# Two attention loops: other places in TensorE's order for the mixing products, and a later value copy

**Profile.** One profiled execution on the slowest core, in us unless ns is written; L12 is line 12 of the kernel. 1 busy time (PEld: TensorE's weight loads), 2 busy tenths in 40 slices (PEclk: granted clock), 3 DMA queues, 4 the chain that ended last, 5 costly groups with the idle time before them and its releaser, 6 DMA issues.

```text
span 1259.4 us, 19239 instructions
## 1 busy us (share of the span) xinstructions
PE 1244.9 (99%) x7192; PEld 1003.7 (80%) x7192; DVE 702.1 (56%) x1486; ACT 672.4 (53%) x1278; POOL 370.2 (29%) x191
## 2 busy tenths in 40 slices
PE   9999999999999999999999999999999999999998
PEld 8777777778877777689676888888988888888887
DVE  6766667775575766565798546684662121221223
ACT  6766666675437676635567886753542242331331
POOL 0000000004310000054487774123255344353450
PEclk9999999999999999999999999999999999999999
DMA  5322243343332322253222022331363233232232
GB/s 204 107 67 85 84 158 126 119 134 117 100 90 97 101 84 85 83 184 92 68 84 84 18 68 69 117 135 50 102 217 116 71 115 101 84 109 92 84 100 68
DMA packets 38411, 128.11 MB, mean 102 GB/s; under 512 B 4640, under 2 KB 7584, under 8 KB 38320
## 3 DMA queue, kind: packets, MB, share of 16 engines
q1 hardware_dynamic: 35792, 121.91, 30.3%
q10 hardware_dynamic: 2528, 4.98, 1.1%
HBM read 123.43 MB, written 2.13 MB: 100 GB/s over the span
## 4 chain that ended last, share of the span: by engine, by line
PE 80%; ACT 6%; issue 6%; DVE 5%; DMA 1%; POOL 1%; ACTq 0%; DVEq 0%; SPq 0%; POOLq 0%
PE G L868 19%; PE G L870 19%; PE G L869 19%; ACT scr L1249 2%; PE S L1708 2%; PE S L995 2%; PE O L1056 2%; DVE wL L2456 1%; PE T L1035 1%; ACT wH L1953 1%; DMA w<-weights_dram 1%; PE S L1726 1%; PE N L1078 1%; PE G L840 1%; PE G L841 1%
## 5 line engine op out<-in xcount | busy, mean ns | idle before, releaser
L498 POOL TENSOR_TENSOR wL<-w,wH 128x1024 fp32r<-128x1024 f32 x119 | 290.2, 2443 | 831.1 <-ACT wH L1953 831.0
L868 PE MATMUL G<-hi,wH 128*128 128x512 f32 x1208 | 487.1, 403 | 0.5 <-DVE xT L963 0.4
L870 PE MATMUL G<-hi,wL 128*128 128x512 f32 x1208 | 472.5, 391 | 0.0
L869 PE MATMUL G<-lo,wH 128*128 128x512 f32 x1208 | 472.1, 391 | 0.0
L868 PEld LDWEIGHTS G<-hi,wH 128*128 128x128 f32 x1208 | 227.6, 188 | 56.6 <-issue 9.7
L1953 ACT ACTIVATE wH<-w 128x1024 fp32r<-128x1024 f32 x170 | 179.2, 1055 | 170.6 <-PE G L870 111.3
L870 PEld LDWEIGHTS G<-hi,wL 128*128 128x128 f32 x1208 | 227.3, 188 | 49.9
L869 PEld LDWEIGHTS G<-lo,wH 128*128 128x128 f32 x1208 | 228.0, 189 | 44.8 <-issue 1.2
L965 DVE SCALAR_TENSOR_TENSOR xT<-G,modT,xT 128x512 f32<-128x512 f32 x34 | 25.5, 751 | 124.9 <-PE G L870 124.9
L2456 DVE TENSOR_TENSOR wL<-w,wH 128x1024 fp32r<-128x1024 f32 x51 | 62.3, 1222 | 42.3 <-ACT wH L1953 41.5
L2428 ACT ACTIVATE tmp<-G 128x512 f32<-128x512 f32 x31 | 18.6, 600 | 119.7 <-PE G L870 116.1
(11 more groups left out here) (461 smaller groups left out, 1923.9 us busy)
## 6 DMA issues: line engine op xcount, KB each, us to landing
w<-weights_dram SPq DMA_DIRECT2D x170, 512.0 KB, 3.6
adaw<-ada_dram SPq DMA_DIRECT2D x43, 512.0 KB, 4.3
kd<-c_dram ACTq DMA_DIRECT2D x8, 512.0 KB, 3.7
cbias<-ada_dram SPq DMA_DIRECT2D x5, 512.0 KB, 4.3
xT<-x_dram SPq DMA_DIRECT2D x4, 512.0 KB, 8.0
out_dram<-xT SPq DMA_DIRECT2D x8, 256.0 KB, 2.6
scr<-ca_dram SPq DMA_DIRECT2D x2, 512.0 KB, 4.9
kd<-cbias SPq DMA_DIRECT2D x8, 128.0 KB, 3.2
```

Of the source, the lines that this page charges most:

```text
L498: g.tensor_tensor(wL[:, u.slot], w32[:, u.slot % 2], wH[:, u.slot].bitcast(f32), ALU.subtract).then_inc(w_lo, 1)
L868: mm(home[:, :], whi, H[:, k, :], start=(k == first), stop=False)
L869: mm(home[:, :], whi, L[:, k, :], start=False, stop=False)
L870: last = mm(home[:, :], wlo, H[:, k, :], start=False, stop=(k == final))
```

**Starting point.**

- Median of the runs: 1260.44 us
- The profiled execution's own time (its span): 1259.4 us
- TensorE products busy (PE): 1244.9 us, 99%, 7192 instructions
- TensorE weight loads busy (PEld, beside the products): 1003.7 us, 80%
- VectorE busy (DVE): 702.1 us, 56%
- ScalarE busy (ACT): 672.4 us, 53%
- GpSimd busy (POOL): 370.2 us, 29%
- Granted TensorE clock: 9 tenths or more in all 40 slices

**Computes.**

```python
# attention A: causal, with forget gates; blocks of 128 queries
logits = einsum('bqhd,bkhd->bhqk', qi, k) * scale + ci[..., :, None] - c_k[..., None, :]
p = softmax(where(causal, logits, -inf))
o = einsum('bhqk,bkhd->bqhd', p, v)
h = h + (o * silu(gate)) @ w_out_a
# attention B: window of 128, 4 shared key and value heads, a sink per head
probs = softmax(concat([logits, sink]))[..., :-1]
o = einsum('bnhgqk,bnkhd->bnqhgd', probs, v_band)
h = h + (o * silu(gate)) @ w_out_b
```

**Patch.** In attention A the mixing of round 0 moves from in front of the sums and the first half of the third projection to behind them, next to the scores of round 2. The mixing of round 2 and the spread leave the end of a pass: the mixing stands in the next pass right before the scores of round 0, the spread right behind them, and the value transposes come directly behind the second half of the gate projection. The last pass keeps both at its end. In attention B the mixing of round 1 moves behind the first half of the gate projection, next to the scores of round 1, and the spread behind those scores. On VectorE the value copy of A moves behind the logits of round 0 and gets a wait for the mixing that still reads `vp`.

```diff
--- before.py
+++ after.py
@@ -1471,7 +1471,11 @@
                 more = n < 7
                 if more:
                     gemm_a(n + 1, 0, FIRST if n else range(2, 4))
+                if n:
+                    mix_a(pe, n - 1, 2)
                 scores_a(pe, n, 0)
+                if n:
+                    spread_a(pe, n - 1)
                 if more:
                     gemm_a(n + 1, 0, SECOND)
                     gemm_a(n + 1, 1, FIRST)
@@ -1483,10 +1487,10 @@
                     gemm_a(n + 1, 1, SECOND)
                 else:
                     gemm_az(n, SECOND)
-                mix_a(pe, n, 0)
                 if more:
                     sum_parts_a(pe, n + 1, 0, mark("a_gated", n) if n else mark("a_sum1_taken", 1))
                     gemm_a(n + 1, 2, FIRST)
+                mix_a(pe, n, 0)
                 scores_a(pe, n, 2)
                 turn_a(pe, n, 1)
                 if more:
@@ -1500,12 +1504,11 @@
                 turn_a(pe, n, 2)
                 if more:
                     gemm_az(n, SECOND)
+                    turn_v(n + 1)
                 else:
                     output_a(0, range(4, 7))
-                mix_a(pe, n, 2)
-                spread_a(pe, n)
-                if more:
-                    turn_v(n + 1)
+                    mix_a(pe, n, 2)
+                    spread_a(pe, n)
             output_a(1, range(7))
             output_a(2, range(7))
             for n in range(3):
@@ -1602,11 +1605,12 @@
                     gemm_q(n + 1, SECOND)
                 if n == 7:
                     gemm_z(n, range(4, 6))
+                gemm_z(n, range(6, KT) if n == 7 else range(6) if n == 0 else FIRST)
                 if n:
                     mix_b(pe, n - 1, 1)
+                scores_b(pe, n, 1)
+                if n:
                     spread_b(pe, n - 1)
-                gemm_z(n, range(6, KT) if n == 7 else range(6) if n == 0 else FIRST)
-                scores_b(pe, n, 1)
                 turn_b(pe, n, 0, 0)
                 if n < 7:
                     sums_q(pe, n + 1)
@@ -2531,12 +2535,13 @@
                 more = n < 7
                 if n:
                     scale_a(dve, n - 1, 3)
-                dve.wait_ge(sem("a_vturn"), n + 1)
-                v.tensor_copy(vp[:, :, :], T[0][:, :].rearrange("p (q d) -> p q d", q=NQ)).then_inc(sem("a_v"), 1)
                 split_a(3 + 4 * n)
                 if n:
                     silu_vector_1(dve, "a", n - 1, zraw[:, :], th[:, :])
                 logits_a(dve, n, 0)
+                dve.wait_ge(sem("a_vturn"), n + 1)
+                wait(dve, sem("a_o"), 3 * n)
+                v.tensor_copy(vp[:, :, :], T[0][:, :].rearrange("p (q d) -> p q d", q=NQ)).then_inc(sem("a_v"), 1)
                 if n:
                     silu_vector_2(dve, "a", n - 1, zraw[:, :], th[:, :], mark("a_gated", n - 1))
                     gate_a(dve, link, n - 1)
```

**Outcome.** Change in run time: +0.28%.

The changed kernel takes 1263.82 us (median of 7 runs, 1262.88 to 1265.2) beside 1260.44 us before (7 runs, 1259.88 to 1261.51): a ratio of 1.0028, 95% interval 1.0018 to 1.0037, or 3.5 us slower by the ratio (the two medians differ by 3.4). The profiled execution itself took 1264.58 us over a span of 1262.8 us; before, the span was 1259.4 us.

What follows compares the result with a forecast made beforehand. TensorE was taken to bound the kernel, so only order costs could be gained: A's first mixing 0.8 to 1.4 us, third 0.3, B 0.3 to 0.6, summed as about 2.1, giving 1258.4 us, range 1256.2 to 1260.4.

Steps and rivals of the forecast that it cites:

- What bounds the kernel: Whole kernel: TensorE bounds it, busy 1244.9 of 1259.4 us, almost without a gap in the two attention loops.
- a block of small products alone between wide ones: Lone mixing block between projection products: 0.09 us more entering, 0.11 more leaving, about 0.20 us per excursion.
- The sum for attention A: First mixing: seven excursions saved, 1.4 us at most, or 0.8; third mixing: 0 to 0.09 us each, 0.3 in all.
- The sum for attention B: One excursion less in seven passes, but a new operand-kind change between spread and transposes: gain 0.3 to 0.6 us.
- The sum itself: Total gain over attention A and B, stated as about 2.1 us.
- In B the spread is just in time, and what follows barely moves: Attention B: spread ends about 478.50, VectorE's second gating product began at 478.61; ScalarE's rounding and weight copy barely move.
- The rival of the prediction: Attention B: late spread shifts ScalarE's work, mixing waits 0.5 us in each of seven passes, 1261.8 us; no separate chance.
- Waits in A: Attention A: gating has several us of slack; value copy is needed only a score block and 24 wide products later.

**Why the prediction was wrong.**

The prediction was 1258.4 us, range 1256.2 to 1260.4, with 6% for slower; measured were 1263.82 us. **The main cause: in attention B the change put the spread of the softmax shares behind the next scores, and VectorE's gating waits for that spread. In the last pass this costs 4.29 us (the gating product waits 4.33 us there), and in the passes before it 1.43 us, against 2.80 us that attention A gains.** With the spread of the last pass alone put back in front of the scores the kernel took 0.9989 of the time before, where the full change took 1.0028; with it in front in all passes it took 0.9984, and VectorE waited for no spread; in its trace the 1.43 us were back as well.

- **What bounds the kernel, and that a block of small products alone between wide ones costs TensorE about 0.20 us for leaving the wide products and coming back:** right. TensorE was busy 99% before and after. In attention A each of seven passes became 0.40 us shorter.
- **The sum for attention A, 0.8 to 1.4 us for the mixing of round 0 and about 0.3 for that of round 2:** right in mechanism, too small. By the starts of the same wide products on either side of each place in a pass, round 0 gave back 0.22 us (1.23 less 1.01) and round 2 0.18 us (1.87 less 1.69) per pass. The mis-sized term is that of round 2: I counted the places at which TensorE leaves the wide products, found them equal, two before and two after, and gave 0 to 0.09 us, yet the new grouping (transposes alone; mixing, scores and spread together) was 0.18 cheaper. With A's edits alone the kernel took 0.9978 of the time before, 2.8 us less, and all of it passed through B.
- **The sum for attention B, 0.3 to 0.6 us:** not kept. With the mixing moved and the spread in front of the scores, TensorE's lead over the kernel before grew by 0.05 us in each of passes 1 to 4, which is at the lower end of the forecast; but its two waits for VectorE's rotated queries, in passes 5 and 7, grew and took it back, and from the start of B to pass 7 the lead grew by 0.02 us in all. Why a pass yields 0.05 us here and 0.22 in A is in part read from the traces: the bfloat16 products of the mask, with which the scores of B begin, had entered behind a wide product after 0.23 us (395.95 to 396.18), as another wide one does, so there was no entry to save.
- **The sum itself:** the terms as given add up to 1.4 to 2.3 us, with 1.85 in the middle and not 2.1. This bears on nothing that follows.
- **"In B the spread is just in time, and what follows barely moves":** this is the step that failed, and with it the sign. I read it from one pass, the fifth. Before the change VectorE and ScalarE enter attention B ahead of TensorE, whose early passes take 20.0 us (scores at 396.72 and 416.72) and theirs 20.5 (exponentials at 403.01 and 423.48); by the fifth pass TensorE has caught up and waits for them (0.54 us at 467.05). There the gating product did wait only 0.17 us. In pass 1 the same product had run at 396.76 before the change, a full 1.02 us before the transposes behind the scores (397.78), the place up to which the spread was to move: that row of the old trace forecast the wait of 1.29 us that came. ScalarE's rounding, the gating's low part and the maxima stand in line behind the gating, so the delay was passed on from pass to pass. With the lead of VectorE and ScalarE gone in pass 1, TensorE waited from pass 2 on: 0.33 to 0.34 us for exponentials in passes 2, 4 and 6, and 0.66 to 0.68 us for rotated queries in passes 3, 5 and 7.
- **The last pass was not looked at.** Between its first and its second scores stand 12 wide products and not 24, so TensorE comes to the second scores early, and it waited 0.98 us for the exponentials although it did mixing and spread ahead of them. The mixing and the spread were what filled the time: with the spread behind the scores the wait was 2.39 us, and the gating product, free to run at 515.3 when the one ahead of it was done (514.60 and 0.69), ran at 519.61. The next exponentials follow the gating product by 5.8 us in either kernel, so they were late as well, and TensorE waited another 1.34 us for them at 526.66, where it had not waited before. With a filling of unused products in the first wait, the clock held, the gating product waited 2.75 us and not 4.33, and 2.73 us of loss stayed; so of the 4.29 us some 2.7 are the place of the spread and 1.6 the clock. This split stands on one trace of either kernel.
- **The rival of the prediction, that the late spread shifts ScalarE's work and the mixing waits 0.5 us in each of seven passes, for 1261.8 us:** it had the right cause, but the wrong place, size and spread over the passes, and it did not have the clock. The mixing never waited longer than before (0.5 us in all, against 0.7); the waits came in front of the scores and the transposes, and most of the loss came in the last pass. After the 2.39 us of waiting the granted clock stood at 0.50, that is 1.2 GHz, and the scores took 2.08 us for 1.14. The Trainium skill (TensorE: Matmul & The Clock Gate, "What's actually happening") says that a gate in front of the array lets through a share of the pulses by how busy TensorE has been recently. By that rule the trace agrees at this place: half the pulses after the idle time, and all of them when the wait was filled.
- **Waits in A:** right. Neither the later value copy nor the later gating put a wait into A; the profile lists none there.

The part of the difference behind pass 7, 0.5 us, is nothing that the edits touch: two periods of lower clock fall at other places in each trace (before near 735 and 825 us, after near 571 and 782), each worth 1.4 to 1.8 us by the starts of the same products, and they nearly cancel.

**What to carry to other kernels.**

In a kernel whose main engine is 99% busy, small products that stand alone between large ones of another kind may be worth grouping (0.2 us each in attention A, 0.05 in B, where later waits took it back); but ask of each moved product who waits for its result, not only what it waits for. Check the slack of that reader in the first, a middle and the last pass of the loop, since one pass read for all gave the wrong sign here. Work that stands in front of a wait is free as long as the wait lasts: moved behind it, it costs its own time, whoever needs its result starts later, and the engine's idle time may cost it its clock as well.

**What was not expected of the hardware.**

- Idle time and clock: TensorE kept 1.00 through 1.34 us of waiting with the spread in front, and fell to 0.50 after 2.39 us and after 2.42 us in the two traces with the spread behind. But no length of wait explains every fall. At the end of the same pass, behind waits of 1.34 and 0.43 us, the changed kernel kept 1.00, where the kernel with the filling, behind waits of 1.36 and 0.44 us, fell to 0.50. And before the change the clock fell from 822 us on, to 0.50 at 824 to 826, where TensorE had counted as busy for 5.94 of the 6 us before,

```profile
820.00:822.00 2.00, 1.94 (x18) 1.80 (x17) 2.00 (x3) 0.45 (x1) 1.48 (x1) 1.00 0.01 4
822.00:824.00 2.00, 2.00 (x11) 1.65 (x11) 2.00 (x3) 0.00 (x0) 0.87 (x1) 0.78 0.00 0
824.00:826.00 2.00, 2.00 (x6) 1.60 (x5) 2.00 (x6) 0.79 (x2) 0.00 (x0) 0.50 0.22 20
```

  at the end of a stretch of small products of at most 128 columns (816.92 to 822.55). What it was in that stretch that let the clock fall was not tried.
- Such falls go with a good part of the noise. Of 29 executions of the kernel before on one chip, the three with a mean granted clock of 1.000 had spans of 1257.0 to 1257.4 us, the four with 0.993 or 0.994 spans of 1261.0 to 1263.2: a difference of the size that is sought here, so one execution on either side would not have shown it.
- The order of small products sets what they cost by a tenth of a microsecond at each place: 0.34 us from the first wide product to the second behind a mixing, 0.22 behind other wide products, for the same work.
